# Delta-rule outputs moved into the next pair, a threshold search's end in smaller steps, and 56 search hops ahead of the delta rule in place of 40

## The diff under test

Three things are changed. The scaling, transposing and gating of a pair's second output go from the head of the next pair to inside it, and those of its first output from the third chunk to the fourth; both get places of their own in PSUM (columns 3072 and 3584 instead of 768), the second a new scratch, and the gate's loads move accordingly. The last pair and the sample keep their order. The end of the search and the masks yield 16 times more (30 hops in place of 14). `B_A` is 56 instead of 40.

```diff
@@ -488,11 +488,11 @@
         G_HOPS = 4 * (5 + 10 + 12) + (5 + 6 + 5)
         I_HOPS = len(index[0]) + 2
         A_HOPS = 3 * ADA_P + 1
-        B_HOPS = 3 * 32 + 1 + 14
+        B_HOPS = 3 * 32 + 1 + 30
         D_HOPS = ND * DH + D_TAIL
         D_A = 12 * DH
         D_I = D_A - DH - I_HOPS
-        B_A = 40
+        B_A = 56
         G_D = 92
         order = weave(D=DH) + weave(D=I_HOPS, I=I_HOPS) + weave(D=D_I, A=A_HOPS, B=B_A) + \
             weave(D=D_HOPS - D_A, G=G_D, B=B_HOPS - B_A) + weave(G=G_HOPS - G_D, T=T_HOPS) + weave(S=S_HOPS)
@@ -687,12 +687,14 @@
                             sp.wait_ge(*g["nat"].at(l, q + 1))
                             for p, t in enumerate(PAIRS[q + 1]):
                                 load_q(t, p)
-                        for i in range(23 if q < 4 else 12):
+                        for i in range(4):
                             yield
-                        if q < 3:
-                            sp.wait_ge(*g["out"].at(l, 2 * q + 2))
-                            for p, t in enumerate(PAIRS[q + 2]):
-                                load_gate(q, t, p)
+                        if 1 <= q <= 3:
+                            sp.wait_ge(*g["out"].at(l, 2 * q))
+                            for p, t in enumerate(PAIRS[q + 1]):
+                                load_gate(q - 1, t, p)
+                        for i in range(19 if q < 4 else 8):
+                            yield
                         if q == 3:
                             sp.wait_ge(*g["out"].at(l, 8))
                             sp.dma_start(s0, a["gstate"][l]).then_inc(*gstate_in.up())
@@ -975,11 +977,11 @@
                                start=(k == 0), stop=(k == KT - 1))
                     i.then_inc(*vn_done.up())
 
-                def turn_out(t):
+                def turn_out(t, o):
                     pe.wait_ge(*g["on"].at(l, t + 1))
                     ot = gbuf[0]["ot"].rearrange("p h v -> p (h v)")
                     for hp in range(2):
-                        i = nc.tensor.transpose(PS[:, 768 + hp * 128:896 + hp * 128], ot[:, hp * 128:(hp + 1) * 128], ident)
+                        i = nc.tensor.transpose(PS[:, o + hp * 128:o + 128 + hp * 128], ot[:, hp * 128:(hp + 1) * 128], ident)
                     i.then_inc(*g["ot"].up())
 
                 def gdn_pe():
@@ -998,12 +1000,12 @@
                             i = mm(PS[r, o:o + 64], ga[r, t, h:h + 1].to_broadcast([64, 64]), tri[r, r],
                                    start=False, stop=((p, h) == (np_ - 1, 3)))
                         i.then_inc(*g["row"].up())
-                        if q:
-                            turn_out(PAIRS[q - 1][1])
+                        if sample:
+                            turn_out(7, 768)
                         yield
                         pe.wait_ge(*g["sq"].at(l, q + 1))
-                        if q:
-                            pe.wait_ge(*g["out"].at(l, 2 * q))
+                        if sample:
+                            pe.wait_ge(*g["out"].at(l, 8))
                         for p in range(np_):
                             i = mm(bank(p), b64, d["sqb"][:, p * 512:(p + 1) * 512], start=True, stop=True)
                         i.then_inc(*g["ss"].up())
@@ -1058,6 +1060,8 @@
                                 i = mm(PS[r, 1024 + x * 64:1088 + x * 64], d["ub"][r, x, :], d["tt"][r, x, :],
                                        start=True, stop=True)
                             i.then_inc(*g["w"].up())
+                            if v == 1 and 1 <= q <= 3:
+                                turn_out(2 * q - 1, 3584)
                             yield
                         pe.wait_ge(*g["t"].at(l, q + 1))
                         if sample:
@@ -1076,14 +1080,16 @@
                                         z0 = (h % 2) * 512 + x + hp * 64
                                         i = mm(PS[r, z0:z0 + 64], d["qkn"][o, p, k + hp, r], gS[o, hp, :], start=True, stop=True)
                                 i.then_inc(*g["ks"].up())
+                                if p == 1 and c == 1 and q < 3:
+                                    turn_out(pair[0], 3072)
                                 yield
                                 pe.wait_ge(*g["r"].at(l, ch))
                                 for h in range(4):
                                     i = mm(PS[r, 1024 + h * 64:1088 + h * 64], d["tt"][r, 4 * p + h, :], d["R"][r, h, :],
                                            start=True, stop=True)
                                 i.then_inc(*g["z"].up())
-                                if p == 1 and c == 0:
-                                    turn_out(pair[0])
+                                if p == 1 and c == 0 and q == 3:
+                                    turn_out(pair[0], 768)
                                 yield
                                 pe.wait_ge(*g["vn"].at(l, ch))
                                 for h in range(4):
@@ -1761,14 +1767,31 @@
                         else:
                             yield
                         yield
-                    for i in range(14):
+                    for i in range(30):
                         yield
 
                 def gdn_act():
                     lv = 0
+
+                    def out_scale(t, d, scratch):
+                        sc.wait_ge(*g["oe"].at(l, t + 1))
+                        for h in range(4):
+                            act_(scratch[:, h, :], d["ot"][:, h, :], ACT.Square, accum_out=gst[:, h:h + 1])
+                        dr()
+                        exp_table()
+                        act_(gst[:, 4:8], gst[:, 0:4], ACT.Ln, scale=1.0 / 64, bias=eps_t[:, :])
+                        dr()
+                        act_(gst[:, 0:4], gst[:, 4:8], ACT.Exp, scale=-0.5)
+                        dr()
+                        for h in range(4):
+                            act_(d["ot"][:, h, :], d["ot"][:, h, :], ACT.Copy, scale=gst[:, h:h + 1])
+                        dr().then_inc(*g["on"].up())
+
                     for q, pair in enumerate(PAIRS):
                         d, np_, sample = gbuf[q // 4], len(pair), q == 4
                         n = 512 * np_
+                        if 1 <= q <= 3:
+                            sc.wait_ge(*g["r"].at(l, 4 * q))
                         for p in range(np_):
                             sc.wait_ge(*gq_in[p].at(l, q + 1))
                             i = act_(d["sqb"][:, p * 512:(p + 1) * 512], glq[p][:, 0:4, :].rearrange("p c t -> p (c t)"), ACT.Square)
@@ -1789,6 +1812,8 @@
                         sc.wait_ge(*g["nat"].at(l, q + 1))
                         act_(d["kvn"].rearrange("p a b c -> p (a b c)"), PS[:, 0:n], ACT.Copy).then_inc(*g["kvn"].up())
                         yield
+                        if 1 <= q <= 3:
+                            out_scale(2 * q - 1, gbuf[0], bank(6, 256).rearrange("p (h v) -> p h v", h=4))
                         yield
                         yield
                         for v in range(1, (3 if sample else 5) + 1):
@@ -1798,24 +1823,10 @@
                             yield
                             yield
 
-                        def out_scale(t):
-                            sc.wait_ge(*g["oe"].at(l, t + 1))
-                            for h in range(4):
-                                act_(d["am"][:, h, :], d["ot"][:, h, :], ACT.Square, accum_out=gst[:, h:h + 1])
-                            dr()
-                            exp_table()
-                            act_(gst[:, 4:8], gst[:, 0:4], ACT.Ln, scale=1.0 / 64, bias=eps_t[:, :])
-                            dr()
-                            act_(gst[:, 0:4], gst[:, 4:8], ACT.Exp, scale=-0.5)
-                            dr()
-                            for h in range(4):
-                                act_(d["ot"][:, h, :], d["ot"][:, h, :], ACT.Copy, scale=gst[:, h:h + 1])
-                            dr().then_inc(*g["on"].up())
-
                         if sample:
                             for i in range(3):
                                 yield
-                            out_scale(8)
+                            out_scale(8, d, d["am"])
                             yield
                             yield
                             break
@@ -1823,8 +1834,8 @@
                             for c in range(2):
                                 yield
                                 yield
-                                if c == 1:
-                                    out_scale(t)
+                                if c == 1 and (p == 0 or q == 3):
+                                    out_scale(t, d, d["am"])
                                 yield
 
                 def ssd_act():
@@ -2404,10 +2419,18 @@
                         def quad(x):
                             return x.rearrange("p (a h) c -> p a h c", h=4)
 
-                        if q:
+                        def second_out(b0):
                             dv.wait_ge(*g["ot"].at(l, 2 * q))
```

(20 more changed lines are left out.)

## The program it belongs to

```python
def _gdn_chunk(S, inp):                       # one chunk of the delta rule, per head
    ...
    sol = lax.linalg.triangular_solve(a_mat + jnp.eye(c, dtype=a_mat.dtype), rhs, ...)
    u, w = sol[..., :dv], sol[..., dv:]
    v_new = u - jnp.einsum('bhik,bhkv->bhiv', w, S)
    ...
    S = (S * jnp.exp(g_last)[..., None, None] + jnp.einsum('bhjk,bhjv->bhkv', ..., v_new))
    return S, o.transpose(0, 2, 1, 3)
...
o = o * lax.rsqrt(jnp.mean(o * o, axis=-1, keepdims=True) + EPS) * norm_g.astype(f32)
o = o * jax.nn.silu(gate.astype(f32).reshape(B, T, GDN_HEADS, GDN_DV))
...
score = jnp.where(admissible[None], score, -jnp.inf)
_, sel = lax.top_k(score, topk)               # dsa_attend; the kernel makes masks of it
```

## Where the time went without the edit

| | before |
|---|---|
| median of 3 runs | 4203.19 us (4201.57 to 4205.64) |
| the profiled execution's own time | 4209.69 us |
| its span in the profile | 4207.5 us |
| PE busy | 3971.7 us (94%) |
| DVE busy | 2239.4 us (53%) |
| ACT busy | 1084.4 us (26%) |
| share of the chain that ended last | PE 78%, DVE 12%, DVEq 3%, ACT 3% |

### Its profile

One profiled execution on the slowest core, in us unless ns is written; L12 is line 12 of the kernel. 1 busy time (PEld: TensorE's weight loads), 2 busy tenths in 40 slices (PEclk: granted clock), 3 DMA queues, 4 the chain that ended last, 5 costly groups with the idle time before them and its releaser, 6 DMA issues.

```text
span 4207.5 us, 54716 instructions
## 1 busy us (share of the span) xinstructions
PE 3971.7 (94%) x21264; PEld 2219.8 (53%) x21264; DVE 2239.4 (53%) x4580; ACT 1084.4 (26%) x2250; POOL 66.9 (2%) x124
## 2 busy tenths in 40 slices
PE   6999997898999999999999999978899999999997
PEld 3545554567555555555554455545675545554553
DVE  3256666546455444554543566675463654445446
ACT  2246553344210000000022565534341100000001
POOL 0000000000000000000000000000000000000000
PEclk9999998899999999999999999989999999999998
DMA  6233111233322231120132121112223111111111
GB/s 225 75 127 140 48 54 38 99 109 126 105 76 91 91 121 61 41 83 33 43 119 80 53 75 48 59 63 99 104 98 112 51 41 41 32 40 58 68 35 60
DMA packets 128066, 327.94 MB, mean 78 GB/s; under 512 B 10816, under 2 KB 61696, under 8 KB 121280
## 3 DMA queue, kind: packets, MB, share of 16 engines
q1 hardware_dynamic: 107968, 268.79, 18.4%
q0 software_dynamic: 9792, 35.86, 2.2%
q10 hardware_dynamic: 10048, 19.80, 1.6%
HBM read 261.42 MB, written 54.47 MB: 75 GB/s over the span
## 4 chain that ended last, share of the span: by engine, by line
PE 78%; DVE 12%; DVEq 3%; ACT 3%; issue 2%; ACTq 1%; DMA 1%; SPq 0%
PE PS L1401 36%; PE PS L865 11%; PE PS L1145 5%; PE PS L1424 4%; DVE big L2037 3%; DVE big L2040 2%; PE PS L850 2%; DVE big L2216 2%; PE PS L974 2%; PE PS L1312 2%; PE PS L1494 1%; DVE hT L2040 1%; PE PS L799 1%; PE PS L903 1%; PE PS L1332 1%
## 5 line engine op out<-in xcount | busy, mean ns | idle before, releaser
L865 PE MATMUL PS<-hT,ring 128*128 128x512 f32 (+1 forms) x2304 | 840.8, 509 | 2.8 <-ACTq L1720 2.8
L865 PEld LDWEIGHTS PS<-hT,ring 128*128 128x128 f32 x2304 | 370.9, 195 | 322.4 <-issue 306.1
L1401 PE MATMUL PS<-hT,ring 128*128 128x512 f32 x832 | 367.8, 593 | 6.7 <-issue 6.7
L1401 PE MATMUL PS<-xT 128*128 128x512 f32 x704 | 309.9, 592 | 3.5 <-DVEq L2783 2.7
L1401 PE MATMUL PS<-hT,xT 128*128 128x512 f32 x704 | 310.8, 594 | 0.0
L1401 PEld LDWEIGHTS PS<-hT,ring 128*128 128x128 f32 x832 | 156.9, 190 | 207.6 <-issue 207.3
L1754 ACT ACTIVATE big<-xT,tk 128x896 bf16<-128x896 f32 (+2 forms) x192 | 232.1, 1209 | 55.3 <-DVEq L2233 43.8
L2216 DVE TENSOR_SCALAR_CACHE_REDUCE big<-xT,tk 128x384 bf16<-128x384 f32 (+5 forms) x262 | 215.2, 821 | 26.0 <-issue 0.5
L1145 PE MATMUL PS<-big,ring 128*128 128x512 f32 x512 | 227.0, 592 | 0.0
L1401 PEld LDWEIGHTS PS<-xT 128*128 128x128 f32 x704 | 133.5, 190 | 172.9 <-issue 167.8
L1565 ACT ACTIVATE big<-big 128x1152 f32<-128x1152 f32 x72 | 83.9, 1165 | 543.7 <-DVEq L2966 529.6
(11 more groups left out here) (391 smaller groups left out, 5311.0 us busy)
## 6 DMA issues: line engine op xcount, KB each, us to landing
big<-in_w_ada SPq DMA_DIRECT2D x80, 512.0 KB, 6.1
ring<-in_w_in SPq DMA_DIRECT2D x54, 512.0 KB, 3.6
scr<-big POOLq DMA_DIRECT2D x40, 576.0 KB, 3.3
ring<-in_w_gate SPq DMA_DIRECT2D x44, 512.0 KB, 3.6
ring<-in_w_up SPq DMA_DIRECT2D x44, 512.0 KB, 4.5
ring<-in_w_out SPq DMA_DIRECT2D x32, 512.0 KB, 3.6
hT<-in_kcache SPq DMA_DIRECT2D x16, 1024.0 KB, 6.6
hT<-in_vcache SPq DMA_DIRECT2D x16, 1024.0 KB, 6.9
```

The lines of the kernel that those rows point to most:

```text
L865: x = mm(PS[:, o:o + m], w[:, k, :], hT[:, k, c0:c0 + m], start=(k == 0), stop=(k == KT - 1))
L1401: i = mm(bank(b), w[:, k, :], x[:, k, :], start=(k == 0), stop=(k == n - 1))
```

## A guess before measuring

TensorE was taken as the bound until VectorE or ScalarE answers late. Gains of 51 us less 26 us lost made 25 us gained: 4178 us, range 4130 to 4222.

## Measured

The edit hardly moved the run time (+0.29%).

The changed kernel took 4216.34 us (median of six runs, 4213.57 to 4220.73) beside 4204.26 us before: a ratio of 1.0029, 95% interval [1.0017, 1.0042]. It is slower by 12 us. The profiled execution took 4215.75 us, its span is 4213.3 us.

The account below looks back on a forecast made before the run.

Parts of the forecast that it names:

- gain for the search's end: Both layers, TensorE's wait for a chunk's new values and the slow clock around it: 17 us and 20 us gained.
- its smaller steps: Search's end in 30 hops instead of 14 leaves about 5 of 22.6 us waiting for new values: 17 us gained.
- the clock around the long wait behind it: Around the 9.2 us wait and the stretch behind it, lost clock speed comes back: 20 us in both layers, an estimate.
- the charge for the 16 hops: Ahead of the delta rule, 30 us of added VectorE work a layer meets perhaps 15 us free: 13 us a layer lost.
- The moved outputs: Outputs' turns leave the head of a pair: 8 us from their waits, 6 us from queries and keys.
- the turns: TensorE's 12.3 us of waits for scaled outputs: 7 of 10 such waits should go, 8 us gained.
- the queries and keys: TensorE's 18.3 us of waits for normalised queries and keys: 6 us gained with ScalarE free earlier.
- The way by which it could end slower: Ahead of the delta rule, VectorE and ScalarE saturated: 60 us lost against 31 gained, 4232 us; slower given 0.20.
- the search's density behind the delta rule's start: In both layers, search density behind the point where the hops are added stays as it was; no gain or loss counted.

## Review

### Why the prediction was wrong

**The main cause.** The 16 search hops that were moved ahead of the delta rule cost 38.8 us: with 40 hops in place of 56, and the rest of the change kept, the kernel took 4177.5 us in place of 4216.3. The rest of the change gained 27 us, so the whole lost 12. Put alone into the kernel before, the 16 hops cost 46 us (4251.0 us), so the parts do not simply add up. They bring VectorE more work where it has no room and where TensorE was busy for 119.82 of 120.00 us, so every late answer lengthens the kernel. That in the first layer it is VectorE's work, and not the number of round trips to ScalarE, was shown from both sides. With VectorE's counts doubled in nine steps, at 40 hops and the old number of round trips, the same stretch grew from 120.0 to 151.4 us; with those counts left out of the last nine steps ahead, at 56 hops, TensorE had no idle time in the part that this relieved (38.20 busy of 38.20 us, against 41.35 of 47.30). Leaving out ScalarE's counts there saved 2.9 of 144.8 us. In the second layer, where the delta rule began 19.5 us later, TensorE waited for ScalarE (12.9 us in place of 2.8), and ScalarE for VectorE (28.3 us in place of 17.2). Leaving out VectorE's counts gave 7.5 us back there, leaving out ScalarE's 3.8; that VectorE's lateness is passed on through ScalarE is read from these waits, and how much of the loss is ScalarE's own work stays open.

**The steps that failed.** The prediction was a sum of 51 us gained and 26 us lost. Two of its steps failed, and a third was too small. The largest error is 37 us of gain for the search's end: 17 us for its smaller steps and 20 us for the clock around the long wait behind it. The smaller steps alone gained nothing (4205.0 us, ratio 1.0001 [0.9991, 1.0011]): the long wait went, but TensorE waited for the state (12.4 us in place of 0.5) and in the attention (11.2 us in place of 4.2) instead.

The second is the charge for the 16 hops: "VectorE has perhaps 15 us free there; TensorE may run one tile ahead. I charge 13 us a layer", 26 us in all, where they cost 38.8. The mechanism was named and its size was off by nearly half: the stretch grew by 24.8 us in the first layer, and in the second the delta rule began 19.5 us later. Both numbers behind the charge were too high. The prediction had VectorE take up 30 us of work; its busy time in the stretch rose by 18.9 (92.78 to 111.72 us), 21 with the spaces between instructions. The price was read from an early step with seven small instructions on 128x7 and one of the modulation, and the five steps that were moved are later ones with four. Of this work little found room: TensorE's idle time rose by 15.1 us, and its matmuls took 9.7 us longer at a lower clock, which the charge did not hold. That the charge was not further off is luck, as work and room were overstated together.

As to the room, VectorE's busy time left 27 us of those 120 us. Only 9.8 us of them were waits (7.1 for the modulation sums, 2.7 for ScalarE); the other 17.4 lie between instructions. The small ones on 128x7 take 0.17 us and start 0.25 us apart. These spaces did not fill when work was added: the changed kernel has 19.9 us of them, and 13.2 us of waits of VectorE, in a stretch in which TensorE waited 15.2 us for VectorE. The Trainium skill, "VectorE: DVE Perf Modes", section "The TRN2 errata — SBUF-src ops pay a fixed extra latency per instruction", gives such instructions a fixed cost that does not shrink with their size, and 0.17 us for seven columns agrees with that.

**The gain that was larger.** The moved outputs, put at 14 us (8 for the turns, 6 for the queries and keys), were worth 27.5 us on top of the smaller steps (4205.0 to 4177.5). In the two profiles TensorE's idle time fell by 22.0 us and its busy time by 6.5. All ten waits for the outputs' scaling went, 12.8 us, where the prediction counted seven; the wait for the queries and keys fell by 4.0 us (18.5 to 14.5). The rest is spread over other waits and was not taken apart, and the outputs' turns, their places in PSUM and the gate's loads were moved together.

**What was right.** The way by which it could end slower was named (VectorE saturated ahead of the delta rule, TensorE idle with a lower clock on top), with 4232 us, but as the less likely one. That the search's density behind the delta rule's start stays as before was right too; beside a denser search (40 hops), it is worth 7.1 us in the first layer and nothing in the second (457.5 us beside 456.1).

### What to carry to other kernels

Before work is moved into a stretch, read there which engine ends the waits, and do not take span less busy time for room: the spaces between small dependent instructions stayed as they were (17.4 and 19.9 us), and even waits that a row shows need not lie where the work comes (9.8 us before, 13.2 after). Read the price of the work from the piece that is moved: here an early step stood for later, cheaper ones. Work of a helper engine was cheapest where the engine that sets the time already waited: the same 16 hops cost 24.8 us of the first layer where TensorE was never idle, and 7.1 us behind, where it idled for 41 to 49 us. Parts of a joint change should be timed apart: here one part gained 27.5 us, one nothing and one lost 39.

### What the runs showed of the hardware

In this kernel short waits cost more than their length. In the first layer's stretch ahead of the delta rule TensorE waited four times, 6.0 us at the longest, and 15.2 us in all; its mean granted clock fell from 1.00 to 0.93 and the same matmuls took 129.56 us in place of 119.82. That is 0.6 us of slower work for each microsecond of waiting. Ahead of the longest wait the clock was 1.00, right behind it 0.50, and then 1.00 again. Where the waits were gone (the part relieved of VectorE's counts) it was 1.00 throughout.
